# A 17th slot in the ring of expert weights, partly in scratch memory

**Profiler page.** One profiled execution on the slowest core, in us unless ns is written; L12 is line 12 of the kernel. 1 busy time (PEld: TensorE's weight loads), 2 busy tenths in 40 slices (PEclk: granted clock), 3 DMA queues, 4 the chain that ended last, 5 costly groups with the idle time before them and its releaser, 6 DMA issues.

```text
span 1263.4 us, 13922 instructions
## 1 busy us (share of the span) xinstructions
PE 1174.2 (93%) x5904; PEld 601.7 (48%) x5904; DVE 435.4 (34%) x744; ACT 268.8 (21%) x406; POOL 0.2 (0%) x4
## 2 busy tenths in 40 slices
PE   7999999999999999999999998988998898889987
PEld 5899978888633433343343333323433343333332
DVE  7688968866421221221122121211211122121112
ACT  6965546454210110010010001000100010010001
POOL 0000000000000000000000000000000000000000
PEclk9999999999999999999999999999999999999999
DMA  9444425597799999999999999999999999999996
GB/s 322 135 137 138 141 74 178 179 387 285 273 401 429 428 407 427 428 427 427 427 429 428 426 428 427 427 428 428 427 428 428 428 427 428 427 427 428 428 425 253
DMA packets 66651, 455.71 MB, mean 361 GB/s; under 512 B 6842, under 2 KB 23515, under 8 KB 39453
## 3 DMA queue, kind: packets, MB, share of 16 engines
q1 hardware_dynamic: 64868, 453.99, 88.1%
q10 hardware_dynamic: 1720, 0.82, 0.2%
HBM read 453.74 MB, written 1.05 MB: 360 GB/s over the span
## 4 chain that ended last, share of the span: by engine, by line
PE 69%; DMA 25%; DVE 3%; ACT 1%; issue 1%; SPq 0%; DVEq 0%; ACTq 0%
PE bank L1079 23%; DMA ring<-in_w_gate_up 22%; PE bank L1097 13%; PE total L808 7%; PE bank L808 5%; PE total L796 4%; PE bank L796 3%; DMA ring<-in_w_down 3%; PE bank L847 3%; PE bank L1065 2%; PE bank L871 1%; PE bank L1086 1%; PE total L1109 1%; ACT xn_area L1504 1%; DVE qk_area L1939 1%
## 5 line engine op out<-in xcount | busy, mean ns | idle before, releaser
L1079 PE MATMUL bank<-ring,hy_area 128*64 128x512 f32 x2048 | 456.7, 598 | 28.7 <-DMA ring<-in_w_gate_up 28.7
L1079 PEld LDWEIGHTS bank<-ring,hy_area 128*64 128x64 f32 x2048 | 140.8, 137 | 322.2 <-issue 264.3
L1097 PE MATMUL bank<-ring,xn_area 128*64 128x512 f32 x992 | 219.9, 595 | 20.3 <-ACT xn_area L1504 20.3
L1939 DVE TENSOR_SCALAR qk_area<-bank 128x512 f32<-128x512 f32 x32 | 22.1, 691 | 393.0 <-PE bank L1079 393.0
L1097 PEld LDWEIGHTS bank<-ring,xn_area 128*64 128x64 f32 x992 | 68.5, 137 | 150.0 <-issue 123.9
L1950 DVE SCALAR_TENSOR_TENSOR xn_area_r<-bank,tmp_area,xn_area_r 128x512 fp32r<-128x512 f32 x31 | 23.3, 751 | 304.9 <-ACT xn_area_r L1511 304.9
L1500 ACT ACTIVATE qk_area<-qk_area 128x512 f32<-128x512 f32 x32 | 20.2, 631 | 494.5 <-DVE qk_area L1939 494.5
L1621 DVE TENSOR_TENSOR front_r<-ring,slot_r 128x1024 fp32r<-128x1024 f32 x66 | 80.4, 1221 | 33.5 <-ACT slot_r L1320 33.4
L1320 ACT CAST slot_r<-ring 128x1024 fp32r<-128x1024 f32 x66 | 69.1, 1048 | 53.9 <-PE total L808 25.6
L1511 ACT ACTIVATE xn_area_r<-bank,tmp_area 128x512 fp32r<-128x512 f32 x31 | 21.3, 687 | 228.6 <-PE bank L1097 211.5
L871 PE MATMUL bank<-tmp_area_r 128*128 128x512 f32 x128 | 38.2, 420 | 15.0 <-issue 8.5
(11 more groups left out here) (353 smaller groups left out, 1222.4 us busy)
## 6 DMA issues: line engine op xcount, KB each, us to landing
ring<-in_w_gate_up SPq DMA_DIRECT2D x116, 2048.0 KB, 30.1
ring<-in_w_down SPq DMA_DIRECT2D x56, 2048.0 KB, 33.0
ring<-in_w_in SPq DMA_DIRECT2D x31, 1024.0 KB, 5.6
ring<-in_w_gate_up SPq DMA_DIRECT2D x24, 1024.0 KB, 8.1
ring<-in_w_down SPq DMA_DIRECT2D x15, 1024.0 KB, 11.4
ring<-in_w_branch_gla SPq DMA_DIRECT2D x4, 1024.0 KB, 5.2
ring<-in_w_branch_hy SPq DMA_DIRECT2D x4, 1024.0 KB, 7.8
ring<-in_w_out SPq DMA_DIRECT2D x4, 1024.0 KB, 7.3
```

What stands on the lines that cost most here:

```text
L1079: last = pe.matmul(banks[bk][half * CAP:(half + 1) * CAP, :], xeT[:, j, q, :], slot(where(j))[:, c:c + 512], start=False, stop=(j == GU_CH ...
L1097: last = pe.matmul(banks[to][half * CAP:(half + 1) * CAP, :], half_of(turned, f), slot(where(j))[:, c * D + half * 512:c * D + (half + 1) ...
L1939: nc.vector.tensor_scalar(gate, banks[0][:, :], LIMIT, None, ALU.min).then_inc(gate_ready, 1)
```

**Starting point.**

| | before |
|---|---|
| median of 3 runs | 1266.63 us (1264.79 to 1267.1) |
| profiled execution | 1265.14 us, span 1263.4 us, granted clock 0.997 |
| TensorE matmul busy | 1174.2 us, 93% |
| TensorE weight load busy | 601.7 us, 48% |
| VectorE busy | 435.4 us, 34% |
| ScalarE busy | 268.8 us, 21% |
| moved by DMA | 455.71 MB, mean 361 GB/s |
| double loads, 2048 KB each | 116 + 56, median 30.1 and 33.0 us to landing |
| TensorE idle before the gate and up matmuls, ended by a transfer | 28.7 us |

**Reference program.**

```python
# SEQ 256, D 1024, 32 experts, top 4, all float32
xn = rms_norm(x, norm1_w)
q, k, v, r, a_low, hy_in, gates = split(xn @ w_in)
merged = sigmoid(g_gla) * (gla(q, k, v, r, a_low) @ w_branch_gla) + sigmoid(g_hy) * (hyena(hy_in) @ w_branch_hy)
h = x + merged @ w_out                      # the output projection
hn = rms_norm(h, norm2_w)
combine = softmax over the top 4 of (hn @ router_w + router_b)
for e in range(32):
    gate, up = split(hn @ w_gate_up[e] + b_gate_up[e])      # 1024 x 2048
    act = min(gate, 7) * sigmoid(1.702 * min(gate, 7)) * (clip(up, -7, 7) + 1)
    h = h + combine[:, e] * (act @ w_down[e] + b_down[e])   # 1024 x 1024
out = rms_norm(h, norm_f_w)
```

**Modification.** The ring gets 17 slots, and chunk n goes to slot (n + 8) mod 17. The 17th begins where the fourth `w_hi` buffer lies and ends in the first 1024 columns of `tmp_area`, whose small tensors of the expert part move further up. The high parts of the last eight units (the output projection) go to memory of the attention part that is no longer read, and not into slots 15 and 4. Of the first loads, chunks 5, 7 and 13 are sent as soon as the last `wh` product is there, chunk 8 when `merged` is complete, chunks 9 to 12 as the last four front chunks are used up, and chunk 15 after the output projection. A double load can't wrap from slot 16 to slot 0, and starts on an even chunk; where it would wrap, there are two single ones.

```diff
--- before.py
+++ after.py
@@ -45,7 +45,7 @@
 
 
 SLOT = 2048
-SLOTS = 16
+SLOTS = 17
 HALF = 512
 FCOLS = 256
 FSLOTS = 4
@@ -156,7 +156,8 @@
 
     loads, n = [], 0
     while n < E * CH:
-        width = 1 if n < 2 * SLOTS or n >= E * CH - 2 * DN_CH else 2
+        at_end = (n + MOE_SHIFT) % SLOTS == SLOTS - 1
+        width = 1 if n < 2 * SLOTS or n >= E * CH - 2 * DN_CH or at_end or n % 2 else 2
         loads.append((n, width))
         n += width
     return loads
@@ -319,20 +320,22 @@
             return ctx.enter_context(nc.semaphore(name))
 
 
-        areas = {"ring": SLOTS * SLOT, **{n: DB * SEQ for n in ("xn_area", "hy_area", "v_area", "gla_area")}, "tmp_area": 5632}
-        ring_parts = {"front": FSLOTS, "slot4": 1, "slot5": 1, "slot6": 1, "slots7_12": 6, "slot13": 1, "slot14": 1, "slot15": 1}
-        parts = {**{n: k * SLOT for n, k in ring_parts.items()}, **{n: k for n, k in areas.items() if n != "ring"}}
-        assert sum(ring_parts.values()) == SLOTS
+        FRONT_SLOTS = SLOTS - 1
+        front_parts = {"front": FSLOTS, "slot4": 1, "slot5": 1, "slot6": 1, "slots7_12": 6, "slot13": 1, "slot14": 1, "slot15": 1}
+        assert sum(front_parts.values()) == FRONT_SLOTS
+        areas = {"tmp_area": 5632, **{n: DB * SEQ for n in ("xn_area", "hy_area", "v_area", "gla_area", "qk_area")}}
+        parts = {**{n: k * SLOT for n, k in front_parts.items()}, "hi_late": DB * P, **areas}
         with ExitStack() as first:
             as_r = {n: first.enter_context(nc.sbuf_tensor(f"{n}_r", [P, size], F32R)) for n, size in parts.items()}
-        ring, xn_area, hy_area, v_area, gla_area, tmp_area = (sb(n, [P, size]) for n, size in areas.items())
-
-        qk_area = sb("qk_area", [P, DB * SEQ])
+        with ExitStack() as first:
+            ring = first.enter_context(nc.sbuf_tensor("ring", [P, SLOTS * SLOT], F32))
+        sb("front_slots", [P, FRONT_SLOTS * SLOT + DB * P])
+        tmp_area, xn_area, hy_area, v_area, gla_area, qk_area = (sb(n, [P, size]) for n, size in areas.items())
+
         x = sb("x", [P, TB, D])
         tab = sb("tab", [P, T_COLS])
         ones = sb("ones", [P, P])
         colw = sb("colw", [P, C_ALL])
-        w_hi_late = sb("w_hi_late", [P, DB * P], F32R)
         small = sb("small", [P, 64])
         flag = sb("flag", [1, 1], I32)
 
@@ -382,7 +385,9 @@
         sq = [absdec, ztokreg]
 
 
-        w_hi = [as_r["slot15"][:, 0:1024], as_r["slot15"][:, 1024:2048], as_r["slot4"][:, 0:1024], w_hi_late[:, :]]
+        w_hi = [as_r["slot15"][:, 0:1024], as_r["slot15"][:, 1024:2048], as_r["slot4"][:, 0:1024], as_r["hi_late"][:, :]]
+        w_hi_out = [as_r[n][:, k * 1024:(k + 1) * 1024] for k in (1, 0) for n in ("v_area", "gla_area")] * 2
+        w_hi_out[6:] = [as_r["tmp_area"][:, 4568:5592], as_r["qk_area"][:, 1024:2048]]
 
         A_COLS = DB * 2 * RANK
         A_PAD = A_COLS + P - 2 * RANK
@@ -440,13 +445,13 @@
         normf = tmp_area[:, 3544:3544 + D]
 
         tmp_r = as_r["tmp_area"]
-        posT_combT = tmp_area[0:2 * E, 128:128 + SEQ]
+        posT_combT = tmp_area[0:2 * E, 1536:1536 + SEQ]
         combT = posT_combT[E:2 * E, :]
-        cslot = tmp_area[:, 384:384 + E + 2]
-        both = tmp_area[:, 512:512 + TB * P].rearrange("p (a e) -> p a e", a=TB)
+        cslot = tmp_area[:, 2080:2080 + E + 2]
+        both = tmp_area[:, 2264:2264 + TB * P].rearrange("p (a e) -> p a e", a=TB)
         b_down = x[E:2 * E, 0, :].rearrange("p (h n) -> p h n", h=2)
-        b_pick = [tmp_r[:, 768 + 256 * k:1024 + 256 * k] for k in range(2)]
-        w_row = tmp_area[:, 1280:1280 + SEQ]
+        b_pick = [tmp_r[:, 1024 + 256 * k:1280 + 256 * k] for k in range(2)]
+        w_row = tmp_area[:, 1792:1792 + SEQ]
         b_raw = tmp_area[:, 5080:5592]
         b_parts = [tmp_r[:, 2520:3032], tmp_r[:, 3032:3544]]
         sel4 = tmp_r[:, 4568:5592].rearrange("p (a q s) -> p a q s", a=TB, q=QUAD)
@@ -457,8 +462,8 @@
         actT = xn_area[:, 0:512].rearrange("p (c s) -> p c s", c=4)
         late = (PLACE[E - 1, 0] + MOE_SHIFT) % SLOTS * SLOT
         actT_last = ring[:, late:late + 512].rearrange("p (c s) -> p c s", c=4)
-        late = (PLACE[E - 1, 1] + MOE_SHIFT) % SLOTS * SLOT - parts["slots7_12"]
-        y_parts_last = [as_r["slots7_12"][:, late + k * 512:late + (k + 1) * 512] for k in range(2)]
+        late = (PLACE[E - 1, 1] + MOE_SHIFT) % SLOTS * SLOT
+        y_parts_last = [as_r["front"][:, late + k * 512:late + (k + 1) * 512] for k in range(2)]
         y_parts = [as_r["xn_area"][:, 512:1024], as_r["xn_area"][:, 1024:1536]]
         selT = as_r["xn_area"][:, 1536:2048].rearrange("p (q t) -> p q t", q=2)
 
@@ -630,7 +635,8 @@
 
         def unit_hi(j):
 
-            return w_hi[j % HI_BUFS].rearrange("p (b n) -> p b n", b=unit_blocks(j))
+            late = j - (len(UNITS) - len(w_hi_out))
+            return (w_hi_out[late] if late >= 0 else w_hi[j % HI_BUFS]).rearrange("p (b n) -> p b n", b=unit_blocks(j))
 
         def slot(s):
             return ring[:, s * SLOT:(s + 1) * SLOT]
@@ -711,7 +717,7 @@
             sp.wait_ge(ohy_ready, DB)
             sp.wait_ge(osq_ready, HEADS)
             sp.dma_start(b_raw, ins["b_gate_up"].rearrange("e (r n) -> (e r) n", r=4)).then_inc(bias_loaded, 16)
-            early = [0, 1, 2, 3, 4, 6, 13, 15]
+            early = [0, 1, 2, 3, 4, 6, 14, 16]
             for c in range(first_late, len(CHUNKS)):
                 for n in early[:1]:
                     moe(n)
@@ -719,14 +725,16 @@
                 front(c)
 
             filled(sp, "wh11")
-            moe(5)
-            for n in (8, 9, 10, 7, 11, 12, 14):
-                if n in (8, 9, 10, 11):
-                    used_up(sp, len(CHUNKS) - 12 + n)
-                elif n == 7:
-                    for half in range(2):
-                        filled(sp, f"wo{half}1")
+            for n in (5, 7, 13):
                 moe(n)
+            sp.wait_ge(merged_ready, 2 * TB)
+            moe(8)
+            for n in (9, 10, 11, 12):
+                used_up(sp, len(CHUNKS) - 13 + n)
+                moe(n)
+            for half in range(2):
+                filled(sp, f"wo{half}1")
+            moe(15)
             for a in range(TB):
                 emptied(sp, f"wo1{a}")
             sp.wait_ge(xe_psum, 1)
@@ -1317,6 +1325,8 @@
                     sc.wait_ge(s, v)
                     if j >= HI_BUFS:
                         unit_done(sc, j - HI_BUFS)
+                    if j == len(UNITS) - 2:
+                        sc.wait_ge(merged_ready, 2 * TB)
                     nc.scalar.copy(unit_hi(j), unit_of(j)).then_inc(w_hi_ready, 1)
                 elif kind == "xT":
                     n, = at
```

**Outcome.** The kernel needs nearly the same time, 0.17% less.

| | before | after |
|---|---|---|
| median | 1266.58 us (20 runs, 1264.79 to 1267.22) | 1264.16 us (20 runs, 1262.54 to 1265.03) |
| ratio after to before | | 0.9983, 95% interval 0.9977 to 0.9990 |
| profiled execution | 1265.14 us, span 1263.4 us | 1262.92 us, span 1261.1 us |
| double loads (2048 KB) | 116 + 56 | 108 + 53 |
| TensorE idle before the gate and up matmuls, ended by a transfer | 28.7 us | 26.8 us |

The change made the kernel 2.42 us faster by the medians, 0.17% by the ratio. The runs of every kernel of this study lie in two groups 1.3 to 1.8 us apart (for before, 1264.8 to 1265.5 and 1266.3 to 1267.2 us), which is told at the end; the kernel after is 2.1 us faster by the means of the lower groups and 2.2 us by those of the upper ones. A profile is therefore read from the first expert matmul on, and the part ahead of it by itself.

What follows compares the result with a forecast made beforehand. The prediction took weight transfers as the bound, so that the end follows the last gap's load. Its only term, one used chunk sooner (1.77 us), gave 1266.63 - 1.8 = 1264.8 us, range 1262.6 to 1266.6 us.

Steps and rivals of the forecast that it cites:

- within 0.2%: Whole kernel: a time within 0.2% of before, chance 0.66; faster by over 0.2% had 0.27, slower by over 0.2% had 0.07.
- the path it named: Last gap, 448 to 452 us: chunks 60 and 61 go out one used chunk sooner, 1.77 us, and the end follows.
- What bounds it: Expert weight ring: transfers bind at 428 GB/s from 600 to 1200 us; how early they become unbroken counts.
- three loads that go out sooner: Before 337.8 us: chunks 5, 7 and 13 are sent earlier into a stretch that has room; no term in the sum.
- What the slot is worth: Gap at 448 to 452 us: the double needs 45 used chunks instead of 46, going out 1.77 us sooner.
- The naive value: 17th slot: one more chunk of 1 MB at 428 GB/s would gain 2.45 us on its own.
- Everything behind moves with it: Behind the gap at 448 to 452 us: all is unbroken transfer and moves with the load, 1.77 us sooner.
- Singles in place of doubles cost nothing: Slot wrap and start: 11 doubles become 22 singles, at no cost, as singles ran at 426 GB/s at 370 to 380 us.
- The far worse case of the forecast: The 22 singles run at 366 GB/s, as at 340 to 345 us: 9 us more, 1274 us; no chance of its own.
- The split weights move with the same work: Output projection: its split weights move to other memory with the same work; no term in the sum.
- The sum: Whole kernel: 1266.63 - 1.8 = 1264.8 us.

**Why the prediction was right in its total and wrong in two of its terms.**

The measured time, 1264.16 us, is 0.6 us below the forecast of 1264.8 us and inside its range, and the change of 0.17% is the "within 0.2%" that was given the largest chance. The main cause of the gain is twofold. With the 17th slot the load behind the last gap of the transfers waits for one used chunk less and goes out 1.71 us sooner, of which 0.91 us are left when the last weights have landed. And one buffer of split weights lies at a place from which TensorE reads without being slowed, so that the experts begin about 1 us sooner, which the forecast did not have. That the total came so close is luck: the forecast's 1.8 us are 0.9 us from the path it named and 0.95 us from one it had put at nothing.

- **What bounds it.** The forecast said that only transfers that become unbroken sooner move the end. Right. Sending the first loads sooner with the ring left at 16 slots gave 1266.48 us against 1266.55 us, and the slot with its loads sent late took 1263.57 us, no more than the whole change. Sooner loads only moved an idle stretch of the transfers from 310 to 320 us to 320 to 340 us. The forecast counted three loads that go out sooner (chunks 5, 7 and 13). That was misread: chunk 5 went out at the same point before, at 301.0 us, and chunk 13 still earlier. It cost nothing, as the forecast gave these loads no term.
- **What the slot is worth.** The naive value was a chunk of data, 2.45 us; the forecast said 1.77 us, the time in which one down chunk is used, since double loads start on even chunks and the same double then waits for 45 used chunks in place of 46. Right for the wait: counted from the first expert matmul, the load goes out 1.71 us sooner (112.94 us against 114.65), and also with the slot alone (112.94). What it is worth in time is less. From the first expert matmul to the last weights it is 912.86 and 912.75 us in the kernels with 17 slots, and 913.77, 913.78 and 913.79 us in the three with 16 slots and doubles (before, sooner loads, one buffer moved): 0.9 to 1.0 us. With single loads up to chunk 63 and 16 slots the load went out 1.72 us sooner too, but only 0.26 us of that were left at the last weights.
- **Everything behind moves with it.** Missed. It was said that all behind the gap is unbroken and moves along; 0.80 of the 2.66 us by which that load is sooner are gone when the last weights land.
- **Singles in place of doubles cost nothing.** Missed, and the reason for most of the 0.80 us. The forecast took one stretch of 10 us at 426 GB/s as proof, which is too short a stretch to tell: the singles of that very stretch landed 2.48 us after each other on average, which is 423 GB/s. With single loads throughout, 380 to 440 us ran at 422 GB/s against 428 with doubles. Of the 22 singles that replace 11 doubles, 18 lie behind the gap, in nine pairs. In the trace of the kernel after, each of these pairs takes 4.93 to 4.98 us from landing to landing, 4.96 on average, where a double takes 4.89 (median): 9 x 0.067 = 0.6 us. The other 0.2 us stay open; pauses of up to 1.5 us between landings stand in every profile, at differing places. The far worse case of the forecast, 366 GB/s and 9 us, did not come: these singles stand in a full queue. The Trainium skill ("DMA: Bandwidth & Descriptors", "Measured (HBM→SBUF, 128 partitions, SWDGE, issued from GpSimd)") gives 341 GB/s for a transfer of 1 MB by itself and 425 GB/s for 16 MB. The direction agrees here; in a full queue the loss was 422 against 428 GB/s.
- **The split weights move with the same work.** Missed, in the other direction. The forecast thought of the output projection's split weights, and those were indeed worth nothing; the instructions are the same too. But the change also puts the fourth buffer of split weights behind the ring, and a buffer's place has a price. With only that buffer moved in the kernel before, passes that read it took 389 ns in place of 394 to 395, 48 passes 10.88 us in place of 10.99, and the stretch from the projection at 180 us to the first expert matmul 154.24 us in place of 155.38; the median was 1265.52 us against 1266.56, with an interval of the ratio (0.9984 to 1.0002) that just holds 1, so the trace carries this.
- **The sum.** The forecast had -1.8 us. In the profiles it is -0.95 us ahead of the experts, -0.91 us (-1.71 and +0.80) from there to the last weights, and -0.4 us in the last store, which is not the slot's: -2.3 us of span, and -2.42 us between the medians. The two missed terms, about 1 us faster and 0.8 us slower, nearly cancel.

**What to carry to other kernels.**

A ring slot more is worth what it does at the last moment at which the loads wait for a slot, not its bytes and not how early it is first filled; find that moment in the rate of the transfers and look at which used chunk the next load waits for there. With double loads, one slot more moves that wait by one chunk only, and the doubles it breaks up cost something. When a change moves buffers, compare the mean time of the same matmul by operand before and after, for a gain or a loss may come from the place alone.

**What the runs showed of the hardware.**

- **The place of a moving operand.** Of two places for the same 4 KB per partition, one made TensorE's 128x512 passes that read it 394 to 395 ns long by the profile, the other 389. Neighbouring passes from other buffers gained too (391 to 389 ns). The slow place begins at byte 223424 of a partition, which is 64 bytes past a multiple of 128; the fast one at 211072, and that of the kernel after at 147584, are multiples of 128. Whether that is the property that counts stays open, for no run tried another place. `x` and the tables behind it moved in that run too, by 4096 bytes; the slow passes read none of them.
- **Two groups of times.** Two of the profiled executions (16 slots with sooner loads, 17 slots with longer single loads) belong to the upper group. There the first 12 passes on the weights, from 11.4 us on, take 5.24 and 4.84 us; in the five other profiles, all of the lower group, they take 3.0 to 3.1 us. The lines below show single ones, 0.63 us each and not 0.39.

The timeline of TensorE in the kernel with sooner loads and 16 slots:

```profile
11.37 0.79 PE L813 MATMUL total<-slot_r,xn_area_r 128*128 128x512 f32 x1 [0.68 <-DVE xn_area_r L1644]
11.96 0.63 PE L813 MATMUL total<-front_r,slot_r 128*128 128x512 f32 x1
12.39 0.63 PE L813 MATMUL total<-slot_r 128*128 128x512 f32 x1
...
17.68 0.39 PE L813 MATMUL total<-slot_r 128*128 128x512 f32 x1
```

and in the kernel before:

```profile
11.72 0.50 PE L808 MATMUL total<-slot_r,xn_area_r 128*128 128x512 f32 x1 [1.15 <-DVE xn_area_r L1637]
12.06 0.40 PE L808 MATMUL total<-front_r,slot_r 128*128 128x512 f32 x1
12.29 0.39 PE L808 MATMUL total<-slot_r 128*128 128x512 f32 x1
```

The first expert matmul is then at 337.40 us in place of 335.82, and the span 1264.9 us in place of 1263.4: what is lost at 11 us arrives at the end in full, though transfers bound the kernel for the last 900 us, because the end is counted from the load behind the gap and that one waits for TensorE. It is TensorE's clock. The windows give a granted clock of 1.00 for 10 to 17 us in both profiles, but the trace's own record of the clock begins, at full clock, only at 16.19 us in the first and at 10.19 us in the second; ahead of that the 1.00 means that nothing is recorded. Up to there the passes start 0.43 us apart, behind it 0.23 us, nearly the ratio of the two levels, 1.2 and 2.4 GHz. In the other profile of the upper group the record begins at 15.47 us, and the passes shorten from 0.63 to 0.39 us there; in the five of the lower group it begins between 9.95 and 11.40 us, ahead of the first of these passes. The Trainium skill ("TensorE: Matmul & The Clock Gate", "Part 1: The HAM clock gate") states that TensorE runs at 1.2 GHz until it has been kept busy, and at 2.4 GHz then. The traces agree: a first batch of matmuls keeps TensorE busy from 7.04 to 10.7 us in the first profile and from 7.17 to 10.6 us in the second. Why the clock rises some 5 us later in some executions stays open.
